# Decay differences of a linear-attention stage: from GpSimd to VectorE, one head-direction ahead

### Which function is being tuned?

```python
def hgrn2_chunk_scan(q, k, v, logf, s0):
    ...
    def step(s, inp):
        qb, kb, vb, gb = inp
        cum = jnp.cumsum(gb, axis=2)
        diff = cum[:, :, :, None, :] - cum[:, :, None, :, :]
        decay = jnp.exp(jnp.where(within_scan, diff, -jnp.inf))
        scores = jnp.einsum('bhtsd,bhsd->bhts', qb[:, :, :, None, :] * decay, kb)
        o = scores @ vb + (qb * jnp.exp(cum)) @ s
        last = cum[:, :, -1:, :]
        s_new = jnp.exp(last[:, :, 0, :])[..., None] * s + jnp.einsum('bhsd,bhse->bhde', kb * jnp.exp(last - cum), vb)
        return s_new, o
```

### What does the change do?

The subtractions of head-direction 0 are VectorE's first work in the stage; those of x+1 are put between `context_state(x)` and `mask(x)` in VectorE's program. GpSimd has no work left in the stage. Buffers, levels and arithmetic are as before.

```diff
-         summed, mean_ready, root_ready, head_done, act_step, dve_step, pool_step) = semaphores(
+         summed, mean_ready, root_ready, head_done, act_step, dve_step) = semaphores(
...
+            def differences(x):
+                h, r = HD[x]
+                if x >= 2:
+                    dve.wait_ge(scores, 3 * (x - 1))
+                for l in range(NL):
+                    ins = block_differences(dve, EB[:, x % 2, l, :], cum[:, r, h, 0:T], 2 << l, r)
+                ins.then_inc(diff_ready, 1)
+
+            differences(0)
             for x in range(8):
                 merge_kq(x)
                 context_state(x)
+                if x < 7:
+                    differences(x + 1)
                 mask(x)
                 if x % 2 == 1 and x >= 3:
                     normalise(x // 2 - 1)
             normalise(3)
-
-        @block.gpsimd
-        def _(pool):
-            for x, (h, r) in enumerate(HD):
-                if x >= 2:
-                    pool.wait_ge(scores, 3 * (x - 1))
-                for l in range(NL):
-                    ins = block_differences(pool, EB[:, x % 2, l, :], cum[:, r, h, 0:T], 2 << l, r)
-                ins.then_inc(diff_ready, 1)
```

More of the change, by code:

```diff
@@ L723, in hgrn2 @@
          q_decay, kd_turned, kdt_ready, s0_made, s0_out, scores, prod_ready, cross_done, o_done, sq_ready,
-         summed, mean_ready, root_ready, head_done, act_step, dve_step, pool_step) = semaphores(
+         summed, mean_ready, root_ready, head_done, act_step, dve_step) = semaphores(
             ctx, nc, " ".join(f"hg_{s}" for s in """masks_in diff_ready
             e_ready ctx_decay eb_ready kd_ready q_decay kd_turned kdt_ready s0_made s0_out scores prod_ready
-            cross_done o_done sq_ready summed mean_ready root_ready head_done act_step dve_step pool_step""".split()))
+            cross_done o_done sq_ready summed mean_ready root_ready head_done act_step dve_step""".split()))
         block = ctx.enter_context(nc.Block())
```

### Where does the old version spend its time?

How to read it: one execution, slowest core, us unless ns; L and a number is a source line. 1 busy time by engine, 2 the same in 40 slices (tenths; PEclk the granted TensorE clock), 3 DMA queues, 4 the chain that set the end, 5 groups by cost and what they waited for, 6 DMA issues and landing times. The chain is left out here.

```text
span 2900.8 us, 30553 instructions
## 1 busy us (share of the span) xinstructions
PE 2419.8 (83%) x12817; PEld 1656.7 (57%) x12817; DVE 1073.9 (37%) x2183; ACT 602.0 (21%) x997; POOL 51.1 (2%) x135
## 2 busy tenths in 40 slices
PE   5889999899665889959666899999698577998996
PEld 2358888689663689938664443343287543433342
DVE  2333235445555245724652321112136624121112
ACT  0142234445220044611110110110111201100110
POOL 0000000000330000000000000000000000000000
PEclk8989999999777999979888899999898797999998
DMA  9832232234201144353006599999630054999996
GB/s 337 304 131 87 88 109 96 71 116 175 73 1 44 58 147 164 112 163 109 1 1 275 230 430 430 430 429 432 267 127 1 1 212 205 430 431 430 431 430 256
DMA packets 131286, 599.25 MB, mean 207 GB/s; under 512 B 11708, under 2 KB 24326, under 8 KB 105734
## 3 DMA queue, kind: packets, MB, share of 16 engines
q1 hardware_dynamic: 129990, 591.96, 51.3%
q10 hardware_dynamic: 1152, 5.24, 0.5%
HBM read 594.03 MB, written 3.15 MB: 206 GB/s over the span
## 5 line engine op out<-in xcount | busy, mean ns | idle before, releaser
L138 DVE TENSOR_TENSOR n_w_low<-weights,n_w_high 128x512 fp32r<-128x512 f32 (+1 forms) x376 | 250.1, 667 | 357.1 <-ACT n_w_high L132 356.8
L151 PE MATMUL ps<-n_NH,n_w_high 128*128 128x256 f32 (+1 forms) x1056 | 345.4, 327 | 18.0 <-DVE n_w_low L138 17.8
L151 PE MATMUL ps<-n_NL,n_w_high 128*128 128x256 f32 (+1 forms) x1056 | 344.2, 326 | 0.0
L151 PE MATMUL ps<-n_NH,n_w_low 128*128 128x256 f32 (+1 forms) x1056 | 344.0, 326 | 0.0
L132 ACT ACTIVATE n_w_high<-weights 128x512 fp32r<-128x512 f32 (+1 forms) x376 | 229.4, 615 | 385.8 <-PE ps L151 384.5
L2421 PE MATMUL ps<-more,XT 128*64 128x512 f32 x1120 | 296.0, 595 | 10.6 <-DMA weights<-in_moe_w_up 7.1
L2421 PE MATMUL ps<-weights,XT 128*64 128x512 f32 x928 | 255.6, 598 | 8.1 <-DMA weights<-in_moe_w_up 7.7
L151 PEld LDWEIGHTS ps<-n_NH,n_w_high 128*128 128x128 f32 x1056 | 201.9, 191 | 36.7 <-DVE n_NL L405 16.6
L151 PEld LDWEIGHTS ps<-n_NL,n_w_high 128*128 128x128 f32 x1056 | 202.0, 191 | 16.4
L151 PEld LDWEIGHTS ps<-n_NH,n_w_low 128*128 128x128 f32 x1056 | 201.9, 191 | 16.5
L2421 PEld LDWEIGHTS ps<-more,XT 128*64 128x64 f32 x1120 | 93.1, 137 | 170.6 <-issue 170.1
(11 more groups left out here) (527 smaller groups left out, 3405.4 us busy)
## 6 DMA issues: line engine op xcount, KB each, us to landing
more<-in_moe_w_up SPq DMA_DIRECT2D x38, 2048.0 KB, 31.7
more<-in_moe_w_down SPq DMA_DIRECT2D x38, 2048.0 KB, 28.4
weights<-in_moe_w_gate SPq DMA_DIRECT2D x32, 2048.0 KB, 30.0
more<-in_moe_w_gate SPq DMA_DIRECT2D x32, 2048.0 KB, 31.1
weights<-in_moe_w_up SPq DMA_DIRECT2D x26, 2048.0 KB, 29.5
weights<-in_moe_w_down SPq DMA_DIRECT2D x26, 2048.0 KB, 27.0
weights<-in_w_in SPq DMA_DIRECT2D x20, 2048.0 KB, 8.3
weights<-in_mod_w SPq DMA_DIRECT2D x18, 2048.0 KB, 15.7
```

What stands on the lines that cost most here:

```text
L138: dve.tensor_tensor(low, self.source(q), high.bitcast(F32), ALU.subtract).then_inc(self.low_ready, 1)
L151: ins = pe.matmul(out, a, b, start=(first and i == 0), stop=(last and i == 2))
```

### How fast was the old version?

| what | us |
|---|---|
| median of three runs | 2900.93 |
| the profiled execution | 2902.54, span 2900.8 |
| busy over the span: TensorE, VectorE, ScalarE, GpSimd | 2419.8, 1073.9, 602.0, 51.1 |
| the stage, from its first subtraction to its last VectorE row | 744.3 to 892.1 |
| one exponential of eight levels (ScalarE, L817) | 1.91 |
| VectorE's wait for TensorE ahead of the first masking product, x = 0 to 6 | 2.46 to 3.12 |
| the same for x = 7 | 1.50 |
| its wait ahead of the second masking product | 0.56 to 1.20 |
| next stage's first VectorE row | 892.94 |

### What was expected?

The prediction took the stage to be a serial loop through VectorE and TensorE, so that a shorter merge shortens the stage. Its terms gave 2900.9 - 11.3 - 6.1 + 0.6 = 2884 us, with 2877 to 2891 in 8 cases of 10.

### What happened to the run time?

New time over old: 0.9934, so faster.

The changed kernel takes 2881.39 us (median of 4 runs, 2876.28 to 2884.38) against 2900.31 us before (median of 4, one run more than in the table above); the ratio is 0.9934, 95% interval 0.9916 to 0.9953. It is faster by about 19 us.

A forecast was written before the change was run, and what follows sets the result against it.

The forecast's parts named there:

- Four merges, each 2.83 us shorter, 11.3 us: VectorE's merges 1, 2, 3 and 5, slow beside GpSimd's subtractions, were to fall from 6.06 to 3.23 us: 11.3 us gained.
- The start of the stage, 6.1 us: From first subtraction to end of first merge, 14.8 us was to become 8.7 with VectorE subtracting: 6.1 us gained.
- The moved subtractions stick out by 0.6 us in all: Seven series of 3.25 us on VectorE, mostly hidden in waits around masking; two steps exceed these by about 0.3 us each.
- A higher clock of TensorE "nearly cancels": Shorter TensorE pauses may raise its clock; scores end earlier but the subtractions then stick out, a balance of nearly nothing.
- The sum, 2884 us: Whole kernel: 2900.9 - 11.3 - 6.1 + 0.6 = 2884 us; chance 0.87 of being faster by over 0.3%.
- The other side, nothing hidden, 2906 us: Strongest opposing case: none of VectorE's added 22.8 us is hidden, against 17.4 gained, giving 2906 us; chance of slower 0.03.

### Why was the prediction right in its time and wrong in two of its terms?

The main cause is that GpSimd no longer subtracts in SBUF beside VectorE's products. The changed kernel, with GpSimd made to repeat the same subtractions into a tile that nobody reads, took 2901.7 us against 2902.3 us for the kernel before: all of the change's 19 us were gone. The four slow merges (a merge is VectorE's sixteen products for one head-direction), which the change had brought to 3.24 us, were back at 6.01 to 6.07 us.

- **Four merges, each 2.83 us shorter, 11.3 us.** Right. The merges of the head-directions 1, 2, 3 and 5 went from 24.2 to 12.9 us in all, 11.3 us gained. The idea behind it, that a merge's slowness comes from the neighbour alone, was shown by the run with GpSimd put back. The Trainium skill (page "SBUF — State Buffer", section "SBUF: two separate sides") says that VectorE and GpSimd contend for a shared port pair, as a lock held for a whole instruction, where a VectorE instruction has two SBUF inputs and a GpSimd one reads SBUF. The trace agrees with the taking of turns: the engines alternate, 0.42 us for one of each. It also agrees on the two inputs: the masking products, which read one input from PSUM, took 1.223 to 1.225 us before, GpSimd beside them or not. It does not agree everywhere: at the start of the stage one VectorE product was held for 3.99 us, through ten GpSimd instructions.
- **The start of the stage, 6.1 us.** Right: 14.78 us from the first subtraction to the end of the first merge became 8.54, 6.2 us gained. Sixteen subtractions took VectorE about 3.3 us (741.15 to 744.47) where 3.25 were forecast; GpSimd took 5.8.
- **The moved subtractions stick out by 0.6 us in all.** Mis-sized. By the forecast's own terms (3.25 us against waits of 2.46 or 2.54 us and another 0.56) it should have been 0.4 us; but the waits did not stay. In the steps 1, 2, 3 and 5 (a step is the work on one head-direction) the wait that was to hide the subtractions shrank to about 1.5 us, as TensorE ran at its higher clock, and each series stuck out by about 1.0 us. With nearly all of the moved subtractions left out, the time from the copy of the state to the copy of the cross scores, behind the masking, fell from 46.5 to 42.4 us over all eight steps: 4.1 us, not 0.6. That the wait hides the most is right: with the subtractions put ahead of the state's copy, where TensorE waits for VectorE, the kernel took 2910.6 us.
- **A higher clock of TensorE "nearly cancels".** This is the step that failed. The forecast set the earlier scores (a wait of 1.50 us in place of 2.46 to 3.12) against the subtractions that then stick out, and put the balance at about nothing. It left out that the state's products ahead of the scores are also faster (2.69 to 2.93 us from the merge to the copy of the state became 2.17 to 2.18 in those four steps), and that the scores gain more than the subtractions lose: without the subtractions the part behind the state's copy, which took between 5.68 and 6.98 us before, takes 4.71 or 4.72, and they give back only 1.0. Measured alone, by filling TensorE's four pauses in the kernel before with products of no use, the higher clock shortened the stage from 147.8 to 138.4 us, 9.4 us, and the kernel from 2902.1 to 2892.0. In the changed kernel the two parts of the steps between a merge and the copy of the cross scores gained 5.2 us net of the 4.1 us of subtractions, so 9.3 us, which agrees. The pause ahead of the state's products fell from about 3.45 us to 0.6 to 0.8 in these four steps as the merges became shorter, and the clock stayed at 2.4 GHz in them (1.00 granted, before 0.78 to 0.88). The Trainium skill (page "TensorE: Matmul & The Clock Gate", section "What's actually happening") describes the lower clock as the default that activity lifts; the filled pauses agree, with 1.00 granted from 788 to 803 us, where the kernel before had 0.77.
- **The sum, 2884 us, measured 2881.4.** That it came so near is in part luck, as two misses of opposite sign met. The stage gained 23.1 us, not 16.8. Of that the profiled execution shows 19.8 us over the span: it was 3.1 us ahead when the stage began and lost 6.4 us behind it, and no instruction of those parts was changed. The seven kernels profiled, whose code is alike up to the stage, began it anywhere from 740.5 to 746.1 us. Some 2.7 us of the loss lie in the next stage, with TensorE at a lower granted clock: 0.67, 0.73 and 0.79 in three stretches that had 0.76, 0.84 and 0.82 before. From the end of the linear-attention stage to the first VectorE row behind that next stage it took 82.7 to 82.8 us in the kernel before and in the one with GpSimd put back, and 85.2 to 85.7 in the five others, one of which had a linear-attention stage as long as that of before (148.3 us). What sets this was not tried and stays open, as does where the other 3.7 us of the loss lie.
- **The other side, nothing hidden, 2906 us.** It did not come, but it is near: the changed order that hides nothing, with the subtractions ahead of the state's copy, took 2910.6 us.

### What carries over to other kernels?

Work given to GpSimd is not beside VectorE for free: where both work in SBUF, look at what VectorE's own instructions cost while GpSimd runs, as distance between starts, and compare with a place where it is silent. Moving the work to VectorE pays if it stands where VectorE waits for another engine; ahead of work that TensorE waits for, the same instructions cost the whole gain and more (2910.6 us here, 2902.3 before the change). When a pause of TensorE gets shorter, price everything behind it at the higher clock, and the waits in which something is to hide as well.

### What did the hardware show that was not expected?

- VectorE's first product of the first merge in the kernel before stands with 3.99 us, from 752.12 to the end of GpSimd's series, in which GpSimd ran ten subtractions (the row follows this list); in the later merges that it ran beside, the two take turns one by one. The kernels with filled pauses show it again (4.00 us). With waits between GpSimd's levels, in the run with GpSimd put back, the first merge took 5.53 us and no product in it was held. Why one product is held through a series there and nowhere else stays open.
- Taking turns costs less than one after the other: 0.42 us for a pair whose halves take 0.20 and 0.36 us alone.
- Extra TensorE work of no use made the kernel faster: 48 products in four pauses, 2.84 us each pause, brought 10 us (2902.1 to 2892.0).

```profile
752.12 3.99 DVE L748 TENSOR_TENSOR hg_EB<-hg_EB,SG 128x128 f32<-128x128 f32 x1 [8.71 <-ACT hg_EB L817]
```
